# Own-token weight units moved between steps and an fp32 rank projection, in a gated-scan layer on eight cores

### What does this kernel compute?

```python
h = rms_norm(x) * (1 + scale) + shift                  # 256 latent and 256 context tokens, width 2048
a_q, a_i, a_ff, a_fb, a_g, b_q, b_k, b_v, b_rf, b_rb, b_g, m_a, m_b = split(h @ w_in)
f = lb + (1 - lb) * sigmoid(a_ff)                      # the same with a_fb, backward
o_a = scan(a_q, 1 - f, a_i, log(f)) both ways
lf = log_sigmoid(b_rf @ gk_w[0] + gk_b[0]) / 16        # b_rf: 16 columns; the same with b_rb
o_b = scan(b_q / 16, b_k, b_v, lf) both ways, column order
y = sigmoid(m_a) * (norm_gate(o_a, a_g) @ w_pa) + sigmoid(m_b) * (norm_gate(o_b, b_g) @ w_pb)
out = rms_norm(x + gate * (y @ w_out))
```

### Which lines change?

The number of units in a step becomes a function: three in steps 0 and 1, two in steps 2 to 7, three in steps 8 to 20, five in steps 21 to 26, three after. Before it was three, and four in steps 6 to 11. The sum, 126, is the same. From step 19 on all units of a step stand behind the second half of its key product; before, half of them (one of three) stood behind the first half. The stream's order follows. The rank projection is done in fp32 from the unsplit hidden state `xT`, with unsplit weights: 16 matmuls, four side by side in the array, in two halves (`rank_half`), the first behind the first key half and the second among the last units ahead of step 0. The four partial sums lie in four groups of 32 partitions, and the matmul with `fold` that turns the result adds them. The rank weights are loaded at the start, and their splitting on ScalarE and VectorE is gone.

```diff
--- before.py
+++ after.py
@@ -78,28 +78,34 @@
 FIRST_UNIT = {name: M_UNITS.index((name, 0)) for name, _ in GROUPS}
 LAST_UNIT = {name: M_UNITS.index((name, n - 1)) for name, n in GROUPS}
 M_HEAD = FIRST_UNIT["aq"]
-PER_STEP = 3
 K_STEPS = B_TILES + 2 * A_HEADS
-
-LONG_STEPS = range(6, 12)
-STEP_UNITS, _u = [], M_HEAD
-for _k in range(K_STEPS):
-    STEP_UNITS.append(list(range(_u, _u + PER_STEP + (_k in LONG_STEPS))))
-    _u += len(STEP_UNITS[-1])
-REST_UNITS = list(range(_u, len(M_UNITS)))
-
-LEFT = FIRST_UNIT["ai"] - _u
-LEFT_PER_LEVEL = -(-LEFT // (A_LEVELS + 1))
-KEY_HALVES = B_TILES // 2
-
-HALVES_AT = [KT + i for i in (4, 7, 10, 12, 14, 16, 18, 19)]
-KEYS_COME = [KT + i for i in (1, 7, 11, 16)]
 OUT_STEP = 3
 LEV_STEP = OUT_STEP + B_TILES
 UNPERM_STEP = LEV_STEP + B_LEVELS + 2
 G_STEP = UNPERM_STEP + 1
 G_PER_STEP = 3
 G_STEPS = -(-KT // G_PER_STEP)
+
+
+def units_in(k):
+
+    if 2 <= k < B_TILES:
+        return 2
+    return 5 if G_STEP <= k < G_STEP + G_STEPS else 3
+
+
+STEP_UNITS, _u = [], M_HEAD
+for _k in range(K_STEPS):
+    STEP_UNITS.append(list(range(_u, _u + units_in(_k))))
+    _u += len(STEP_UNITS[-1])
+REST_UNITS = list(range(_u, len(M_UNITS)))
+
+LEFT = FIRST_UNIT["ai"] - _u
+LEFT_PER_LEVEL = -(-LEFT // (A_LEVELS + 1))
+KEY_HALVES = B_TILES // 2
+
+HALVES_AT = [KT + i for i in (4, 7, 10, 12, 14, 16, 18, 19)]
+KEYS_COME = [KT + i for i in (1, 7, 11, 16)]
 STREAM, USED_UP = [], []
 for _i in range(M_HEAD):
 
@@ -373,7 +379,7 @@
         region_e = Carve(sb("e_state", [P, 3168]))
         region_e.at = 2 * B_TILES * P + SLOTS
         wr_raw = region_e.take(KT * 2 * RANK)
-        r_raw = wr_raw[0:2 * RANK, :]
+        r_raw = wr_raw
         region_e.at = 0
         bg_s, gate_s, mb_s, ag_s, ma_s, o_t = [region_e.take(CH) for _ in range(6)]
 
@@ -460,7 +466,7 @@
         rstd0_done, xn_done, xT_done, xT_read = sem("rstd0_done"), sem("xn_done"), sem("xT_done"), sem("xT_read")
         mod_ready = sem("mod_ready")
         h32_done, h_hi_done, h_done, own_done = sem("h32_done"), sem("h_hi_done"), sem("h_done"), sem("own_done")
-        wr_hi_done, wr_done = sem("wr_hi_done"), sem("wr_done")
+        wr_here = sem("wr_here")
         m_used, m_read = sem("m_used"), [sem("m_read0"), sem("m_read1")]
         hi_done, lo_done, half_used = sem("hi_done"), sem("lo_done"), sem("half_used")
         rank_done, k_read = sem("rank_done"), sem("k_read")
@@ -562,11 +568,12 @@
             sp.wait_ge(out_saved, 32)
 
 
-        CONSTS, LATE_CONSTS = 4, 7
+        CONSTS, LATE_CONSTS = 4, 6
         @block.gpsimd
         def _(pool):
             for dst, src in ((ident[:, :], ident_d), (lbl, lb_d), (b_col, b_col_d), (g_col, g_col_d)):
                 pool.dma_start(dst, src).then_inc(consts, 16)
+            pool.dma_start(wr_raw, wr_d).then_inc(wr_here, 16)
 
             def own_hidden(part):
 
@@ -577,7 +584,7 @@
             own_hidden(0)
 
             pool.wait_ge(m_used, 2 * KT - RING)
-            for dst, src in ((wr_raw, wr_d), (bgk, bgk_d), (sel, sel_d), (mask_a[:, :], mask_a_d),
+            for dst, src in ((bgk, bgk_d), (sel, sel_d), (mask_a[:, :], mask_a_d),
                              (lm_a[:, :, :], lm_a_d), (perm[:, :, :], perm_d),
                              (row_sel[:, :], row_sel_d)):
                 pool.dma_start(dst, src).then_inc(late_consts, 16)
@@ -585,6 +592,7 @@
             own_hidden(1)
 
             pool.wait_ge(h_done, KT)
+            pool.wait_ge(rank_done, 2)
             pool.drain()
             pool.memset(gk_raw, 0.0).then_inc(gk_zero, 1)
             pool.wait_ge(gk_zero, 1)
@@ -725,10 +733,11 @@
                     turn_quarters(step, {"bqT": 3, "aqT": 4, "obT": 5, "oaT": 6, "yT": 7}[kind], 2 if kind == "bqT" else 4)
                 elif kind == "rankT":
                     pe.wait_ge(rank_read, 1)
+                    pe.wait_ge(fold_here, 16)
                     bank = bank_free(pe, step)
                     for t in range(TILES):
-                        mm = pe.transpose(bank[:, t * 2 * RANK:(t + 1) * 2 * RANK], r_raw[:, t * P:(t + 1) * P],
-                                          ident[0:2 * RANK, 0:2 * RANK])
+                        mm = pe.matmul(bank[:, t * 2 * RANK:(t + 1) * 2 * RANK], r_raw[:, t * P:(t + 1) * P],
+                                       fold[:, 0:2 * RANK], start=True, stop=True)
                     mm.then_inc(done_of(step), 1)
                 elif kind == "rankP":
 
@@ -850,6 +859,16 @@
                 mm.then_inc(half_used, 1)
 
 
+            def rank_half(part):
+
+                pe.wait_ge(wr_here, 16)
+                pe.wait_ge(h_hi_done, (part + 1) * KT // 2)
+                for kt in range(part * KT // 2, (part + 1) * KT // 2):
+                    j = kt % 4
+                    mm = pe.matmul(ps["a"][j * 2 * RANK:(j + 1) * 2 * RANK, :], wr_raw[:, kt * 2 * RANK:(kt + 1) * 2 * RANK],
+                                   xT[:, kt, :], start=kt < 4, stop=kt >= KT - 4)
+                mm.then_inc(rank_done, 1)
+
             XT_AT = 8
             for u in range(HALVES_AT[-1] + 1):
                 if u in HALVES_AT:
@@ -859,6 +878,8 @@
                     else:
                         pe.wait_ge(xT_read, KT)
                     key_half(n, ps_k[n % 2][:, :], 0)
+                    if n == 0:
+                        rank_half(0)
                 group_unit(u)
                 for kt in range(2 * (u - XT_AT), 2 * (u - XT_AT) + 2):
                     if 0 <= kt < KT:
@@ -878,20 +899,11 @@
             rest = list(range(HALVES_AT[-1] + 1, M_HEAD))
             for u in rest[:2]:
                 group_unit(u)
-            pe.wait_ge(wr_done, 1)
+            rank_half(1)
+            for u in rest[2:]:
+                group_unit(u)
             pe.wait_ge(late_consts, 16 * LATE_CONSTS)
-
             pe.wait_ge(part_done, B_TILES)
-            for kt in range(KT):
-                pe.wait_ge(h_done, kt + 1)
-                at = slice(kt * 2 * RANK, (kt + 1) * 2 * RANK)
-                pe.matmul(ps_k[1][0:2 * RANK, :], w_hi[1][:, at], h_hi[:, kt, :], start=kt == 0, stop=False)
-                pe.matmul(ps_k[1][0:2 * RANK, :], w_hi[1][:, at], h_lo[:, kt, :], start=False, stop=False)
-                mm = pe.matmul(ps_k[1][0:2 * RANK, :], w_lo[1][:, at], h_hi[:, kt, :], start=False, stop=kt == KT - 1)
-                if kt == KT - 1:
-                    mm.then_inc(rank_done, 1)
-                if kt in (KT - 5, KT - 1):
-                    group_unit(rest[-1 if kt == KT - 1 else -2])
 
             def decays_of(k):
 
@@ -905,16 +917,14 @@
                 first_slot = MID if k >= B_TILES and (k - B_TILES) % 2 == 0 else 0
                 dst = bank[:, 0:SLOTS - first_slot]
 
-                if k == 1:
-                    pe.wait_ge(rank_read, 1)
-                elif 2 <= k < B_TILES + 2:
+                if 2 <= k < B_TILES + 2:
                     pe.wait_ge(bk_read, k - 1)
                 elif k >= B_TILES + 2:
                     pe.wait_ge(k_read, k - B_TILES - 1)
                 if k < B_TILES:
                     key_half(B_TILES + k, dst, 1)
                     for n, u in enumerate(STEP_UNITS[k]):
-                        if n == 2:
+                        if n == len(STEP_UNITS[k]) - 1:
                             decays_of(k)
                         group_unit(u)
                 else:
@@ -922,7 +932,7 @@
                         key_half(2 * k + half, dst, half, first_slot)
                         if half == 0:
                             decays_of(k)
-                        middle = len(STEP_UNITS[k]) // 2
+                        middle = 0 if k > LEV_STEP + B_LEVELS else len(STEP_UNITS[k]) // 2
                         for u in (STEP_UNITS[k][middle:] if half else STEP_UNITS[k][:middle]):
                             group_unit(u)
                 for step in side_steps(k):
@@ -974,8 +984,6 @@
 
                 k, half = divmod(n, 2)
                 w = arrived(act, ("K", k))
-                if n == B_TILES + 1:
-                    act.wait_ge(rank_done, 1)
                 if n >= 2:
                     act.wait_ge(half_used, n - 1)
                 act.activation(w_hi[half][:, :], w[:, half * (UNIT // 2):(half + 1) * (UNIT // 2)],
@@ -1016,6 +1024,8 @@
 
             def keys_part(n):
                 act.wait_ge(half_used, n + 1)
+                if n == 0:
+                    act.wait_ge(rank_done, 1)
                 act.activation(k_part[n], ps_k[n % 2][:, :], ACT.Copy).then_inc(part_done, 1)
 
             for part in range(2):
@@ -1049,12 +1059,11 @@
                                 split_hi(n + 2)
                     keys_part(B_TILES - 1)
             act.wait_ge(late_consts, 16 * LATE_CONSTS)
-            act.activation(w_hi[1][:, 0:KT * 2 * RANK], wr_raw, ACT.Copy).then_inc(wr_hi_done, 1)
             split_hi(B_TILES)
 
-            act.wait_ge(rank_done, 1)
+            act.wait_ge(rank_done, 2)
             for to, at in SIDE_BY_SIDE:
```

(21 more changed lines are left out.)

### What did one profiled run look like?

How to read it: one execution, slowest core, us unless ns; L and a number is a source line. 1 busy time by engine, 2 the same in 40 slices (tenths; PEclk the granted TensorE clock), 3 DMA queues, 4 the chain that set the end, 5 groups by cost and what they waited for, 6 DMA issues and landing times.

```text
span 905.5 us, 15194 instructions; the slowest of 8 cores (894.6 to 905.5 us)
## 1 busy us (share of the span) xinstructions
PE 798.8 (88%) x5465; PEld 523.0 (58%) x5465; DVE 408.8 (45%) x945; ACT 257.7 (28%) x417; POOL 57.3 (6%) x64
## 2 busy tenths in 40 slices
PE   1465899998989989999999999999999996999755
PEld 0031466554646667677767777676777773777210
DVE  1204115225656667888554455344556546332000
ACT  2226115216655722212123222212332212111100
POOL 1000010202111110000000000000000022400000
PEclk9997999998998999999999999999999998999885
DMA  8999999999899999999998686799999899999995
GB/s 257 332 337 335 323 325 333 279 312 330 251 323 330 317 322 316 297 308 310 333 288 311 204 290 215 269 324 321 316 340 333 290 322 322 282 342 342 340 321 211
DMA packets 39208, 277.41 MB, mean 306 GB/s; under 512 B 4752, under 2 KB 5088, under 8 KB 5856
## 3 DMA queue, kind: packets, MB, share of 16 engines
q1 hardware_dynamic: 37152, 268.71, 89.5%
q10 hardware_dynamic: 720, 4.21, 1.4%
q0 software_dynamic: 1264, 3.53, 1.3%
HBM read 276.17 MB, written 0.26 MB: 305 GB/s over the span
## 4 chain that ended last, share of the span: by engine, by line
PE 66%; DMA 23%; DVE 4%; ACT 3%; issue 2%; DVEq 1%; ACTq 1%; SPq 1%; POOL 0%; POOLq 0%
DMA raw<-weights 18%; PE bank L845 13%; PE bank L674 13%; PE bank L848 12%; PE bank L847 12%; DMA raw_late<-weights 4%; PE bank L709 2%; PE bank L651 2%; PE bank L699 2%; PE bank L694 2%; PE bank L718 2%; PE bank L695 1%; DMA cols<-cond_cols 1%; PE bank L819 1%; PE bank L659 1%
## 5 line engine op out<-in xcount | busy, mean ns | idle before, releaser
L845 PE MATMUL bank<-h_hi,w_hi 128*128 128x512 f32 (+1 forms) x640 | 246.4, 385 | 1.6 <-DVE w_lo L1241 1.5
L847 PE MATMUL bank<-h_lo,w_hi 128*128 128x512 f32 (+1 forms) x640 | 237.6, 371 | 0.0
L848 PE MATMUL bank<-h_hi,w_lo 128*128 128x512 f32 (+1 forms) x640 | 237.5, 371 | 0.0
L1241 DVE TENSOR_TENSOR w_lo<-raw,w_hi 128x1024 fp32r<-128x1024 f32 x76 | 92.2, 1224 | 198.9 <-ACT w_hi L981 198.5
L981 ACT ACTIVATE w_hi<-raw 128x1024 fp32r<-128x1024 f32 x76 | 79.8, 1057 | 312.2 <-DMA raw<-weights 215.6
L845 PEld LDWEIGHTS bank<-h_hi,w_hi 128*128 128x128 f32 x640 | 122.1, 191 | 54.4 <-issue 40.3
L848 PEld LDWEIGHTS bank<-h_hi,w_lo 128*128 128x128 f32 x640 | 121.3, 189 | 16.3
L847 PEld LDWEIGHTS bank<-h_lo,w_hi 128*128 128x128 f32 x640 | 121.8, 190 | 14.1
L674 PE MATMUL bank<-raw,small 128*32 128x512 f32 x256 | 43.8, 770 | 53.3 <-DMA raw<-weights 41.8
L674 PE MATMUL bank<-raw,h_own 128*32 128x512 f32 x616 | 77.9, 606 | 6.9 <-DMA raw<-weights 6.9
L674 PEld LDWEIGHTS bank<-raw,small 128*32 128x32 f32 x256 | 6.6, 120 | 79.2 <-issue 79.1
(11 more groups left out here) (265 smaller groups left out, 912.2 us busy)
## 6 DMA issues: line engine op xcount, KB each, us to landing
raw<-weights SPq DMA_DIRECT2D x211, 1024.0 KB, 10.9
b_state<-weights SPq DMA_DIRECT2D x21, 1024.0 KB, 11.3
raw_late<-weights SPq DMA_DIRECT2D x18, 1024.0 KB, 15.3
a_state<-weights SPq DMA_DIRECT2D x6, 1024.0 KB, 14.0
xs<-tokens ACTq DMA_DIRECT2D x4, 1024.0 KB, 23.7
e_state<-rows POOLq DMA_DIRECT2D x5, 256.0 KB, 8.5
e_state<-level_masks_b POOLq DMA_DIRECT2D x1, 448.0 KB, 9.3
b_state<-decay_weights POOLq DMA_DIRECT2D x6, 64.0 KB, 9.3
```

Source lines behind the costliest of these rows:

```text
L845: pe.matmul(dst, hi, h_hi[:, kt, first_slot:SLOTS], start=n < 2 * B_TILES and i == 0 or kt == 0, stop=False)
L847: pe.matmul(dst, hi, h_lo[:, kt, first_slot:SLOTS], start=False, stop=False)
L848: mm = pe.matmul(dst, lo, h_hi[:, kt, first_slot:SLOTS], start=False, stop=n < 2 * B_TILES and i == KT // 2 - 1 or kt == KT - 1)
L1241: dve.tensor_tensor(w_lo[half][:, :], raw[slot][:, half * (UNIT // 2):(half + 1) * (UNIT // 2)], w_hi[half][:, :].bitcast(F32), ALU.subtra ...
```

### What were the times without the change?

| what | value |
|---|---|
| time, median of 3 (lowest to highest) | 909.46 us (900.65 to 911.5) |
| profiled execution: its time | 907.3 us |
| span of the profiled core (8 cores: 894.6 to 905.5) | 905.5 us |
| TensorE matmul busy | 798.8 us, 88% |
| VectorE busy | 408.8 us, 45% |
| ScalarE busy | 257.7 us, 28% |
| DMA moved, mean rate | 277.41 MB, 306 GB/s |
| TensorE's wait for `raw` weights at units (L674) | 51.8 us in 30 waits |

### Faster or slower?

Run time went up by 3.7%.

The changed kernel took 936.77 us (median of 4 runs), against 905.13 us for the kernel before on the same chip: a ratio of 1.037, 95% interval 1.031 to 1.043. It is slower by 3.7%. The profiled execution took 937.43 us, with a span of 935.5 us on its slowest core.

A forecast was written before the change was run, and what follows sets the result against it. Late weights were taken to bound steps 2 to 7, TensorE steps 21 to 26. Savings of 18, 3, 3 and 0 to 2 us, less 11 and 2, gave some 12 us saved: 897 us, range 884 to 908.

The forecast's parts named there:

- Steps 2 to 7 shrink from 83 to 65 us: Steps 2 to 7, where units leave: late weights set the time; two units a step save 18 us.
- steps 8 to 11 were to give the 3: Steps 8 to 11 lose a unit each, saving about 3 us after what VectorE holds back.
- The rank projection saves 0 to 2 us: Ahead of step 0: the projection falls from 11 us to about 4, but full DMA engines leave 0 to 2 us.
- The bunch saves 0.15 us a step, 3 us: Over 21 steps: one change fewer between matmul kinds per step, near 0.15 us each, 3 us in all.
- Steps 21 to 26 pay 11 us for twelve units: Steps 21 to 26, where units arrive: 12 more units cost TensorE about 0.93 us each, 11 us.
- the 2 us given back for 6 MB a step: Steps 21 to 26: an estimated 2 us loss for loading 6 MB per step of about 19 us.
- room for bytes: Steps 21 to 26: a DMA share of 0.74 to 0.77 leaves room for more weight loads.
- The way to the other side: Steps 21 to 26: bunched units empty the ring, 4 to 5 us waits, lower clock, about 920 us; slower by over 2%: 0.06.

### Why was the prediction wrong?

The main cause of the slowdown: a step with five units, all behind the second half of its key product (a bunch), needs six weight tiles, the five of its units and the key tile of the next step, and the ring has five slots. The sixth tile cannot be asked for before the bunch's first unit is done, and it landed 6.0 to 6.6 us after that, too late to be hidden: ScalarE's split of that tile waited, behind it in order the copies of branch B's turned hidden rows, and for these TensorE. Steps 20 to 26 took 153.5 us instead of 104.1 on the slowest core (148.1 instead of 103.9 in the median over the cores), and that loss of 49 us is more than the 17 to 19 us that the change gained ahead of them. Shown by removal: with the fifth unit multiplying the fourth's weights again, so that TensorE's work and the order of all engines stay and only one tile a step less is loaded, the same steps took 118.9 us and the kernel 898.3 us in its one run, against 902.6 for the kernel before. The bytes alone do not explain it: with all of them loaded, but the units behind both halves of the key product, the steps took 124.3 us.

Point by point:

- **Steps 2 to 7 shrink from 83 to 65 us, because they waited for late weights: right in kind, a little too large.** They took 69 us, a saving of 14 instead of 18. With two units the weights came in time, and VectorE's chain of decays set some steps instead, with waits of up to 2.4 us. With the gain of the steps behind, the return of branch B's scores came 17 us earlier in the median over the cores, where 18 and 3 were forecast; steps 8 to 11 were to give the 3.
- **The rank projection saves 0 to 2 us, because weights set the time ahead of step 0: right.** Alone it moved the kernel by a ratio of 0.999 (0.998 to 1.001).
- **The bunch saves 0.15 us a step, 3 us: right for three units, and that was the trap.** With the bunch put alone into the kernel before, with its three units a step, the kernel took 899.2 us against 902.4, a ratio of 0.995 (0.992 to 0.998). The prediction carried this price over to bunches of five.
- **Steps 21 to 26 pay 11 us for twelve units and 2 us for the DMA engines' lack of slack: this step failed.** They paid 49 us in place of 13, and the term mis-sized is the 2 us given back for 6 MB a step. It was read from the DMA engines' share, 0.74 to 0.77, that there was room for bytes. But a free share is no room when every slot is full: in the changed kernel the load queue stood still for up to 18.8 us at a time (10.7 before) while it waited for a unit to be used. The DMA engines were largely idle then, with a share of 0.34 late in one key product, and at 0.93 in the wait of TensorE that followed. Of the 49 us about 11 are the units themselves (twelve at 0.93 us), 31 are added waits of TensorE (32.7 after 1.7), and the rest of about 7 us falls together with a granted clock of 0.89 over the stretch, after 1.00 before. One more such wait, 5.6 us, fell just behind the stretch.
- **The way to the other side was named, five units in one bunch that empty the ring, 4 to 5 us a step, 920 us, but given a chance of 6%.** It was the case in kind: the waits were about 6 us and the total 936.8 us, and the late tile that TensorE waited for, through ScalarE, was the next step's key tile. What it took to see it was to count the tiles of one step, six, against the five slots, and not the bytes against the rate.
- **It does not matter which tile comes last.** With the key tile moved two places ahead in the stream, TensorE hardly waited for the copies behind its splits (0.8 us in all), but up to 4.5 us at the fifth unit instead, and the kernel took 928.6 us.
- **Even without the bunch the new counts lose.** With the units behind both halves, as before, the kernel took 911.9 us, a ratio of 1.010 (1.007 to 1.012). The 25 us between this and 936.8 are the bunch's on top of the counts; the two were measured on different chips, and the ratios to the kernel before, 1.010 and 1.037, differ by as much. Steps 20 to 26 still took 124.3 us, 20 more than before where the units explain 11, with 7.9 us of the same wait; and the stretch behind them was 6.5 us longer, of which 2.7 us are one more wait of that kind. What is left of it stays open.

### What carries over to other kernels?

When work that brings its own data is moved into a stretch with idle DMA engines, count the tiles that are used between two points at which slots come free, against the slots there are; a mean share of busy DMA does not show it. Look at the load queue's own waits instead. Use up slots as evenly as the loads come: the same units and bytes in two places rather than one were worth 25 us here, while a bunch that fits the ring cost nothing. And look at what else stands in order behind the late tile: here ScalarE's splits held back copies that needed no weights at all.

### What did the runs show of the hardware?

A load of 1 MB that starts into an idle queue, with others issued close behind it, landed 6.0 to 6.6 us after its slot came free (6.09 and 6.56 us in two steps), where a unit is used up by TensorE in 0.93 us. The burst of loads fills the DMA engines meanwhile (a share of 0.93 or more in each of the six waits). The Trainium skill, page "DMA: Bandwidth & Descriptors", section "Anatomy of one DMA — SWDGE (gpsimd) path", gives 2.0 us plus the bytes at 436 GB/s for a transfer issued by GpSimd; an estimate from that page is 4.4 us for 1 MB. The loads here are issued by SyncE, several close together, and no run shows one issued the other way, so for them the measured 6.0 to 6.6 us decide.

The granted clock, a mean here over its two levels of 1.2 and 2.4 GHz, fell after such short waits: 0.86 to 0.88 of full speed in the windows of steps 21 to 24 with their 6 us waits, 0.99 over steps 20 to 26 when the fifth tile was not loaded. In one step it was 1.00 from 480.0 to 488.2 us, ahead of a wait, and 0.78 from 499.4 to 512.0 us, right behind it. A wait of 6 us in a step of some 25 thus cost more than itself: beside 31 us of added waits and 11 us of added units, some 7 us of the loss in steps 20 to 26 fall together with the lower clock, an estimate by difference.
